# Prompt attention in two-head steps, with 16 copies of the bias rows and GpSimd on a share of the probabilities

**Profile.** The page is one execution under the profiler, slowest core; times in us unless marked ns, Lnnn a source line. Parts: engine busy times, 40 slices in busy tenths (PEclk is TensorE's granted clock), DMA queues, the critical chain, the costliest instruction groups (busy, mean ns, idle before and its releaser), DMA issues.

```text
span 3499.3 us, 54391 instructions
## 1 busy us (share of the span) xinstructions
PE 3185.2 (91%) x20626; PEld 2853.6 (82%) x20626; DVE 1008.4 (29%) x1791; ACT 1033.4 (30%) x2111; POOL 1072.5 (31%) x836
## 2 busy tenths in 40 slices
PE   6999998697748799899579999999999999999997
PEld 6999776566745544477479999999999999999996
DVE  2033000027323456500332222222122223434434
ACT  3223221212213255422222222222222223333333
POOL 2444333213001000033433343343343343333341
PEclk8999999858778799999889999999999999999998
DMA  4333223130474500022422222222222222222224
GB/s 128 81 81 84 72 76 104 46 92 14 112 103 138 179 1 1 13 72 69 158 72 81 83 82 81 83 82 81 83 82 81 83 78 80 76 83 77 80 81 149
DMA packets 380006, 289.15 MB, mean 83 GB/s; under 512 B 94573, under 2 KB 320909, under 8 KB 376318
## 3 DMA queue, kind: packets, MB, share of 16 engines
q1 hardware_dynamic: 377896, 279.65, 28.9%
q10 hardware_dynamic: 2016, 8.26, 0.6%
HBM read 264.14 MB, written 31.96 MB: 85 GB/s over the span
## 4 chain that ended last, share of the span: by engine, by line
PE 69%; issue 13%; DVE 5%; POOL 5%; SPq 3%; ACT 2%; another core or an unknown queue 2%; DMA 1%; POOLq 0%; DVEq 0%; ACTq 0%
PE ps L1900 16%; PE ps L1470 11%; PE ps L1472 10%; PE ps L1471 10%; POOL w_lo L1359 5%; PE ps L1791 2%; PE ps L1823 2%; PE ps L1859 2%; PE ps L1860 2%; PE ps L1861 2%; SPq L414 1%; PE ps L1802 1%; PE ps L1744 1%; PE ps L1562 1%
## 5 line engine op out<-in xcount | busy, mean ns | idle before, releaser
L1423 POOL TENSOR_TENSOR w_lo<-w_raw,w_hi 128x512 fp32r<-128x512 f32 x580 | 747.4, 1289 | 1517.7 <-ACT w_hi L889 673.8
L1470 PE MATMUL ps<-hT_hi,w_hi 128*128 128x288 f32 x3520 | 1044.1, 297 | 8.6 <-POOL w_lo L1423 5.7
L1471 PE MATMUL ps<-hT_lo,w_hi 128*128 128x288 f32 x3520 | 1040.3, 296 | 0.0
L1472 PE MATMUL ps<-hT_hi,w_lo 128*128 128x288 f32 x3520 | 1036.6, 294 | 0.0
L1470 PEld LDWEIGHTS ps<-hT_hi,w_hi 128*128 128x128 f32 x3520 | 661.4, 188 | 8.9 <-POOL w_lo L1423 5.9
L1472 PEld LDWEIGHTS ps<-hT_hi,w_lo 128*128 128x128 f32 x3520 | 664.6, 189 | 0.0
L1471 PEld LDWEIGHTS ps<-hT_lo,w_hi 128*128 128x128 f32 x3520 | 662.4, 188 | 0.0
L889 ACT ACTIVATE w_hi<-w_raw 128x512 fp32r<-128x512 f32 x344 | 218.3, 635 | 825.6 <-PE ps L1472 825.3
L1359 POOL TENSOR_TENSOR w_lo<-w_raw,w_hi 128x512 fp32r<-128x512 f32 x176 | 232.8, 1323 | 408.6 <-ACT w_hi L646 408.6
L646 ACT ACTIVATE w_hi<-w_raw 128x512 fp32r<-128x512 f32 x242 | 152.6, 632 | 631.6 <-PE ps L1472 224.3
L630 DVE TENSOR_TENSOR act_lo<-ffn_act_T,act_hi 128x576 fp32r<-128x576 f32 x172 | 217.8, 1267 | 338.0 <-ACT act_hi L623 338.0
(11 more groups left out here) (344 smaller groups left out, 3711.9 us busy)
## 6 DMA issues: line engine op xcount, KB each, us to landing
w_raw<-in_ffn_w_gate SPq DMA_DIRECT2D x172, 256.0 KB, 2.8
w_raw<-in_ffn_w_up SPq DMA_DIRECT2D x172, 256.0 KB, 2.8
w_raw<-in_ffn_w_down SPq DMA_DIRECT2D x172, 256.0 KB, 2.7
w_raw<-in_w_in SPq DMA_DIRECT2D x144, 256.0 KB, 2.7
w_raw<-in_w_out SPq DMA_DIRECT2D x64, 256.0 KB, 2.7
xin<-in_x_prompt SPq DMA_DIRECT2D x8, 1024.0 KB, 10.6
w_raw<-in_w_in SPq DMA_DIRECT2D x64, 128.0 KB, 2.6
cmp_rows<-in_cache_kv SPq DMA_DIRECT2D x64, 128.0 KB, 3.1
```

What stands on the lines that cost most here:

```text
L1423: pool.tensor_tensor(w_lo[:, u % 2, :], w_raw[:, u % 4, :], w_hi[:, u % 2, :].bitcast(F32), ALU.subtract).then_inc(lo_done, 1)
L1470: pe.matmul(o, W[0], X[0], start=(k == 0), stop=False)
L1471: pe.matmul(o, W[0], X[1], start=False, stop=False)
L1472: i = pe.matmul(o, W[1], X[0], start=False, stop=(k == KT - 1))
```

**Old kernel.**

| | before |
|---|---|
| median of the runs | 3502.42 us |
| profiled execution, its own time | 3501.03 us |
| its span | 3499.3 us |
| busy TensorE, VectorE, ScalarE, GpSimd | 91%, 29%, 30%, 31% |
| mean granted clock of TensorE | 0.931 of full speed |

**Reference program.**

```python
def nsa_block(q, gate, q_pos, kc, vc, c_end, imp_map, k_sel, v_sel, kw, vw, kw_pos, rel_table):
    ...
    p_c = masked_softmax(s_c, (dist_c >= 0)[None, :, None, None, :])
    ...
    p_s = masked_softmax(s_s.reshape(b, tq, g, r, k_top * SEL_BLOCK), mask_s)
    ...
    p_w = masked_softmax(s_w, mask_w[None, :, None, None, :])
    o = (gate[:, :, 0, :, :, None] * o_c + gate[:, :, 1, :, :, None] * o_s
         + gate[:, :, 2, :, :, None] * o_w)
```

**Modification.**

1. `brow` goes to DRAM 16 times over instead of 128 (0.67 MB instead of 5.37 MB), and `TT` is loaded in 32 DMAs of 16 partitions each instead of 4 of 128.
2. SP issues the gates and the bias store ahead of group k = 3 of the cache rows, and the loads of the sample's biases ahead of k = 5, instead of all behind k = 8.
3. The loop runs over 32 steps S of two heads (h and h+4, one on each half of the partitions), one query tile i, both branches: four score tiles x = 0..3 in banks 0 to 3, where x%2 is the head and x//2 the branch. There are three sets of `scp`, each of four tiles. PE's order is scores of S, transposes of S-2, values of S-3. Transposes go out in groups of 4, 2, 1 or 1 tiles (for i = 0..3), one ACT copy for each group. Values are 128 columns wide for each key tile, the two heads in turn, and the compressed probabilities are transposed for two heads in each step.
4. DVE scales only x = 0 and 1 (selected branch); POOL scales x = 2 and 3 (window branch).
5. Four semaphores that were each used once become one (`few_T`), and some buffers move.

```diff
@@ sync
             for k, s in enumerate(CORD):
+                if k == 3:
+                    for t in range(NB):
+                        for b in range(3):
+                            sp.dma_start(dram(gsc, 3 * t + b, [[24, NT], [192, NH]]), gdt[8 * t:8 * t + 8, 4, 16 * b:16 * b + 16],
+                                         allow_slow_non_contiguous=True).then_inc(gsc_stored, 16)
+                    sp.wait_ge(rb_ready, 1)
+                    sp.dma_start(rb, brow[:].unsqueeze(1).broadcast_to([NH, 16, BL])).then_inc(rb_stored, 16)
+                if k == 5:
+                    sp.wait_ge(rb_stored, 16)
+                    sp.wait_ge(gsc_stored, 16 * 3 * NB)
+                    sp.wait_ge(masks_set, 2)
+                    for h in range(NH):
...
                 if k >= 4:
...
-                sp.dma_start(TT[:, 4 * j:4 * j + 4, :], dram(rb, 136 + 4 * j * 128 * BL, [[BL - 1, 128], [128 * BL, 4], [1, 512]])).then_inc(ld_TT, 16)
+                for a in range(8):
+                    sp.dma_start(TT[16 * a:16 * a + 16, 4 * j:4 * j + 4, :],
+                                 dram(rb, 64 * j * BL + 136 - 16 * a, [[BL - 1, 16], [16 * BL, 4], [1, 512]])).then_inc(ld_TT, 16)
@@ scalar
+            for S in range(NSTEP + 2):
+                for x in range(5):
+                    if S >= 2 and x <= len(groups(S - 2)):
+                        probs_T_out(S - 2, x)
+                    if S < NSTEP and x < 4:
+                        probs_exp(S, x)
@@ vector
+            for S in range(NSTEP + 4):
+                if S < NSTEP:
+                    scores_min(S)
+                if S == 0:
+                    compressed_probs()
+                if 1 <= S <= NSTEP:
+                    probs_normed(S - 1)
+                if S >= 7 and S % 4 == 3:
+                    prompt_out(dve, (S - 7) // 4)
@@ gpsimd
+            for S in range(NSTEP):
+                U, i, heads = step(S)
+                n, k = 128 * (i + 1), 16 * (S % 2)
+                pool.wait_ge(P_r, S + 1)
+                for x in range(2, 4):
+                    gate = 32 + heads[x % 2]
+                    pool.tensor_scalar(scp[S % 3][:, x, 0:n], scp[S % 3][:, x, 0:n], ast[:, k + 8 + x:k + 9 + x], gdt[:, i, gate:gate + 1],
+                                       ALU.mult, ALU.mult).then_inc(P_q, 1)
@@ tensor
+            def p_scores(S):
+                U, i, heads = step(S)
+                n = 128 * (i + 1)
+                for x in range(4):
+                    h = heads[x % 2]
+                    g, r, q = h // 4, h % 4, 64 * (x % 2)
+                    if S and x % 2 == 0:
+                        pe.wait_ge(P_min, 4 * (S - 1) + x + 2)
+                    pe.matmul(ps[:, x, 0:n], qT[q:q + 64, 4 * (g // 2) + r, 128 * i:128 * i + 128], KTp[q:q + 64, x // 2, g // 2, 0:n],
+                              start=True, stop=True).then_inc(P_mm, 1)
...
+                for br in range(2):
                     for k in range(i + 1):
+                        for par in range(2):
+                            col = 512 * (br + 1) + 256 + 64 * (heads[par] // 4)
+                            pe.matmul(ps[64 * par:64 * par + 64, b, Q], kvt[:, k, col:col + 64], pT[:, S % 2, 2 * br + par, k, :],
+                                      start=(br == 0 and k == 0), stop=False, skip_group_check=True)
```

More of the change, by code:

```diff
@@ L315, in build, with step, groups @@
         C_mm, C_sub, C_exp, C_p = [sem("pa_c_" + x) for x in ("scores", "shifted", "exp", "probs")]
-        NPAIR = 4 * NH
-        def turn(P, br):
-            return 2 * P + br + (P + 3) // 4
+        P_r, P_q = sem("pa_sum_inverses"), sem("pa_window_probs")
+        NSTEP = 2 * NH
+        def step(S):
+            U, i = S // 4, S % 4
+            return U, i, [8 * (U // 4) + U % 4 + 4 * par for par in range(2)]
+        def groups(S):
+            m = max(4 // (S % 4 + 1), 1)
+            return [list(range(x, x + m)) for x in range(0, 4, m)]
+        E0 = [sum(len(groups(Z)) + 1 for Z in range(S)) for S in range(NSTEP + 1)]
         mo = at("mix_out", [128, NTT, D], RB)
@@ L815, in _ @@
                 act.activation(pcp[:, 4 * b:4 * b + 4], pcp[:, 4 * b:4 * b + 4], ACT.Exp, scale=-1.0).then_inc(C_exp, 1)
[L817 to L842, removed]
+            def probs_exp(S, x):
+                n, k = 128 * (S % 4 + 1), 16 * (S % 2)
+                act.wait_ge(P_min, 4 * S + x + 1)
+                act.activation(scp[S % 3][:, x, 0:n], scp[S % 3][:, x, 0:n], ACT.Exp, scale=-1.0, bias=ast[:, k + x:k + x + 1],
+                               accum_out=ast[:, k + 4 + x:k + 5 + x]).then_inc(P_exp, 1)
@@ new lines, in probs_T_out @@
+            def probs_T_out(S, j):
+                i, e, G = S % 4, E0[S] + j, groups(S)
+                act.wait_ge(P_T, e + 1)
+                if j == 0 and S >= 2:
+                    act.wait_ge(P_pv, S - 1)
+                if j < len(G):
+                    x, m = G[j][0], len(G[j])
+                    act.activation(pT[:, S % 2, x:x + m, 0:i + 1, :],
+                                   ps[:, 4 + e % 2, 0:128 * m * (i + 1)].rearrange("p (x k c) -> p x k c", x=m, c=128), ACT.Copy).then_inc(P_Te, 1)
+                else:
+                    act.activation(pcT[:, S % 2, :], ps[0:NCMP, 4 + e % 2, 0:256], ACT.Copy).then_inc(P_Te, 1)
@@ L1799, in p_transposes @@
+            def p_transposes(S):
+                U, i, heads = step(S)
+                for j, xs in enumerate(groups(S)):
+                    e = E0[S] + j
                     if e >= 2:
                         pe.wait_ge(P_Te, e - 1)
[L1801 to L1811 removed]
@@ L1837, in _ @@
+            pe.wait_ge(C_sub, 4)
+            for S in range(NSTEP + 3):
+                if S < NSTEP:
+                    p_scores(S)
+                if 2 <= S < NSTEP + 2:
+                    p_transposes(S - 2)
+                if S >= 3:
+                    p_values(S - 3)
             join(pe, 5)
```

173 lines of the change are left out of this document (70 added, 103 removed).

**Predicted.** PE bounds the kernel, busy 91% of the span, so time is won where it waits or its array is badly filled. 3501.0 less 41.7 (bias store) and 50 (loop) gives 3409 us, range 3388 to 3450.

**After the run.** Faster: a run takes 2.9% less time than it did.

The changed kernel takes **3401.37 us** (median; 3395.28 to 3409.09, 4 runs) where the kernel before takes 3502.73 beside it: a ratio of 0.971, 95% interval 0.9689 to 0.9731. The profiled execution takes 3398.64 us. The prediction was 3409 within 3388 to 3450, so its direction and range held. The gain is about 101 us by the medians (102.4 by the spans of the profiled executions) instead of 92, and the parts are not all of the size that was forecast.

A forecast was written before the change was run, and what follows sets the result against it.

The forecast's parts named there:

- Bias store: Before the sample's attention: smaller, earlier store removes DVE's whole wait for the biases; gain 41.7 us, bounds 36 to 43.
- `bias_p` in 32 DMAs: Load of TT ahead of the loop: data up to 6 us later, hidden by some 9 us of cover; nothing lost.
- PE, 18.6 us for two heads: Loop: PE's scores 4.3, values 5.1, transposes 5.2 and changes of kind 4.0 us sum to 18.6.
- Both halvings: Loop: neighbours on different array halves overlap; for two heads scores fall from 8.5 to 4.3 us, values from 10.3 to 5.1.
- A cost for each narrow matmul: Rival, loop: about 60 cycles on each matmul cost 1.5 us for two heads, 12 in all; 3421 us, chance 0.07.
- ACT, 16.5 us of work and 1.5 us idle in a step: 22: Loop: ACT's work plus idling for PE's transposes sets the period of two heads, 22.4 us, taken as 22.
- Loop: Whole loop falls from 255 to 205 us, a gain of 50, bounds 0 to 60.
- the 20 us of half clock, first wait and end remain: Loop's time outside its steady periods: 20 us at half clock, first wait and end stay as before.
- Clock as a rival: Rival: sparser PE loses full clock for a third of the loop's time, costing 20 us; 3429 us, chance 0.12.
- Better still: Rival: ACT is not starved, or the loop starts warmer; 3395 us, chance 0.10.
- GpSimd as the bound: Rival, loop: slow POOL scalings set the pace; 3544 us at 5 us a piece; chance 0.04, shared with unseen causes.
- The signs: Trace marks: right, no `bias_s` wait, eight score records in about 1.9 us; wrong, `cmp_rows` wait, memset over 10 us late.

The follow-up runs named there:

- e1: Kernel before with only the 16-fold bias store, its early place and the 32 loads of `bias_p`; old loop kept: 3461.61 us, 0.9891 of before.
- e3: Changed kernel with the 16-fold store, gates and small loads back behind all cache rows: 3395.57 us, 0.9699 of before.
- e5: Changed kernel with both heads' score matmuls on the same half of the array's rows: 3430.74 us, 0.9789 of before.
- e6: Changed kernel with one head's value matmuls all ahead of the other's instead of in turn: 3437.32 us, 0.9803 of before.
- e9: Changed kernel with PE's value matmuls put in portions between the groups of transposes: 3387.36 us, 0.966 of before.
- e2: Changed kernel with the 128-fold bias store in its old place and `bias_p` in four DMAs, so the new loop alone: 3436.61 us, 0.981 of before.
- e10: e9 with the second branch's two score matmuls of a step also moved behind the second group of transposes: 3395.73 us, 0.9685 of before.

**Why the prediction was right, step by step.**

- **Bias store, 41.7 forecast, 38.7 measured** (e1 alone 38.8). The hole went as said; the 3 us are lost ahead of it. DVE reaches its copy of `q_s` at 1000.9 instead of 997.8, behind PE's wait of 2.25 us and 3.4 us at half clock from 961.2. The small store takes 8.4 us behind its issue in e3, not 6.7, which cost nothing. The step that was mis-sized is the issue of k = 3 and 4, "12.5 us", which took 17.25; with it "k = 6 in time by 2 us" turned into a wait of 2.25 us at the place that the text named, inside its bounds of 36 to 43. That e1 alone gives nearly the same number is in part luck: in its trace the copy of `bias_s` is 41.2 us earlier, and 2.9 of these are lost before the loop. What the argument missed is that the place is not needed: e3 has the whole gain with the size alone.
- **`bias_p` in 32 DMAs, nothing.** Right, and for the reason given: DVE goes on 7 us later behind its wait, and this is hidden. Each of the last 24 issues takes 0.67 us, between the two bounds of 0.34 and 0.78.
- **PE, 18.6 us for two heads.** 18.72 measured. Both halvings are right by e5 (+3.9 us for two heads where 4.3 were forecast) and e6 (+5.6 where 5.1 were).
- **A cost for each narrow matmul.** It did not come. 32 value records of 128 columns start within 1.9 us, 0.06 us each in two overlapping streams, which is the rate of the wide ones (0.107 for 128 columns in one stream). The Trainium skill's TensorEngine Tiling (Array Packing), Instruction Overhead, speaks of about 60 cycles on each matmul. Read as something added, as the prediction read it, this trace disagrees. The example given there, one column as slow as 60, is a least time, and no run here is narrow enough to show that.
- **ACT, 16.5 us of work and 1.5 us idle in a step: 22.** 14.8 busy and 21.4 measured. The sum of means was too high, since neighbouring ACT instructions overlap in time. The busy time is 1.7 us too high in the sum and the idle time, 4 x 1.5 = 6.0 forecast and 6.6 measured, nearly right. That neither engine fills the period is right: PE is busy 18.7 and ACT 14.8 of 21.4 us, and e9 shortens the period without taking work from either. "ACT idles while PE does values, scores and the first group" is what e9 shortens, from 57.9 to 37.3 us.
- **Loop, 205 forecast, 193.9 measured.** Three terms are off, and not all to the same side. The period saves 0.6 us eight times, 5 us. The clock costs 9 instead of 3: six periods from the copy out at 1206.0 to that at 1343.2 take 137.2 us, and 6 x 21.4 is 128.4. The greatest is the start: "the 20 us of half clock, first wait and end remain", and a further 6 for filling. 193.9 less 8 x 21.4 and the 9 of the clock leaves 14 us for all of that. Half clock lasts 15 us from the loop's start instead of 32. Before, and in e1, it lasts 31 to 32; in e2 again 14. So the new loop brings the clock up earlier; that belongs to the loop, not to what precedes it. In eleven of the twelve kernels with the new loop the half clock of the start is over after 14 to 15 us. In the twelfth, e5, it lasts 28, and e5 differs from the changed kernel in nothing but the half that the scores lie on. So the overlap of the scores is at least a part of what brings the clock up early; why, no run shows.
- **Clock as a rival, 20 us.** The mechanism was real at half its price, three times what the forecast had for it (3 us), and the shorter start paid for it. The mean of 0.93 over 180 us is 12.6 us of lost full-clock time, of which PE's waits absorb a part. e9, with shorter pauses (0.65 us without PE in a period, 2.66 in the changed kernel), has 1.00. e5 and e6 have it too, with 2.2 us of 25.3 and 1.8 of 27.1. This is the trade of busier PE against clock that the text left at 3 us. The Trainium skill's TensorE: Matmul & The Clock Gate (A second HAM failure mode) tells of falls in the clock from short pauses between groups; the traces of the changed kernel and e9 agree.
- **Better still, 3395.** "The loop starts warmer" is near to what happened: it starts at half clock as before, but leaves it 17 us earlier. 3401 lies between this rival and the forecast.
- **GpSimd as the bound.** 983 ns for 512 columns and 485 for 128, 0.73 us a piece on average, far from the 2.7 us from which it would have counted.
- **`few_T`, nothing.** Right: behind the loop the kernels take 2038.5 and 2038.6 us.
- **The signs.** Those of being right came: no wait at `bias_s`, eight score records in 1.99 us, 21.4 us between undisturbed copies out. Two of those of being wrong came as well, at a small price: PE's wait for `cmp_rows` (at 959.9), and DVE's memset more than 10 us late (10.7).
- **How near the sum came is in part luck.** The store gave 3.0 us less than forecast and the clock took 6 more; the start of the loop gave 12 more and the period 5. Another 2.1 us lie between the copy of `bias_s` and the loop and are no more than the scatter of two traces.

**What to carry to other kernels.**

Ahead of moving a slow transfer to an earlier place, ask whether it can be made smaller: here the size alone gave all of the gain, and the move cost waits. Where the forecast sums several stretches, check each by its own trace: the total can be right while its terms are not. Matmuls on different halves of the array overlap only as neighbours in the order of issue, so interleave them one by one. And where two engines hand work over through two buffers, give the one that waits something to do between its groups, in portions: that shortened the loop twice here, once by the waits and once by the clock. Portions that split a group of PE's own work can cost more than they give, as e10 shows.

**What the hardware showed that was not expected.**

- DVE's scaling of a 512-column tile takes 543 ns alone and 734 on average beside GpSimd's scaling (384 columns: 476 and 613; 128: 343 and 370). The average hides two cases, as the changed kernel's timeline shows, taken in narrow windows:

```profile
1276.45 0.55 DVE L1262 TENSOR_SCALAR scores_p<-scores_p,softmax_small,gdt 128x512 f32<-128x512 f32 x1
1276.51 1.04 POOL L1444 TENSOR_SCALAR scores_p<-scores_p,softmax_small,gdt 128x512 f32<-128x512 f32 x1 [2.27 <-DVE softmax_small L1258]
1276.91 0.92 DVE L1262 TENSOR_SCALAR scores_p<-scores_p,softmax_small,gdt 128x512 f32<-128x512 f32 x1
1277.53 0.93 POOL L1444 TENSOR_SCALAR scores_p<-scores_p,softmax_small,gdt 128x512 f32<-128x512 f32 x1
```

  DVE's first scaling starts 0.06 us ahead of GpSimd's first and takes what it takes alone. The second takes 0.92 us and ends 0.28 us behind the end of GpSimd's first. Over the loop this distance is 79, 146, 212 and 280 ns for 128, 256, 384 and 512 columns (a few ns around each, but for the first pair of all). It grows by 67 ns for each 128 columns, and so does the time of DVE's scaling alone. So the second scaling seems to stand still until GpSimd's first is over, and then to run at its own rate: one after the other, not both slower. The Trainium skill's Advanced Engine Details and Errata (GPSIMD Details) names a read and a write interface that the two share, with a conflict where DVE is in a two-port mode or has two SBUF inputs. The scaling has one tensor from SBUF; but its 67 ns for 128 columns are half the 133 to 136 of DVE's minimum pass, which fits a two-port mode, so the trace agrees with the Trainium skill here. The minimum pass, 687 ns in both kernels, says nothing here: it hardly ever runs beside GpSimd's scaling (3 of 128).
- GpSimd scales 512 columns by two per-partition scalars in 983 ns on average (1.04 us the first of a pair, 0.93 the second), cheaper than its two-input subtraction of 1289 ns.
- In the loop of the changed kernel the clock falls again and again to 0.50 for a few us at a time (one such stretch is 1299.1 to 1305.9), where PE is busy 18.7 of the 21.4 us of an undisturbed period; in e9, with PE busy 19.65 of 20.3, it does not in the steady part.
